# Attention of the second block placed between the weight pieces of the q, k, v and gate products

**Trace summary.** One profiled execution on the slowest core, in us unless ns is written; L12 is line 12 of the kernel. 1 busy time (PEld: TensorE's weight loads), 2 busy tenths in 40 slices (PEclk: granted clock), 3 DMA queues, 4 the chain that ended last, 5 costly groups with the idle time before them and its releaser, 6 DMA issues.

```text
span 2417.0 us, 40559 instructions
## 1 busy us (share of the span) xinstructions
PE 2044.4 (85%) x16952; PEld 1557.2 (64%) x16952; DVE 995.0 (41%) x1899; ACT 753.2 (31%) x1323; POOL 7.2 (0%) x16
## 2 busy tenths in 40 slices
PE   5999988989897889756665657989999989798998
PEld 4777764545443667634444435868889878688997
DVE  3245541312221545401010104566566654756665
ACT  3234320000000535200000004465454444754444
POOL 0000000000000000000000000000000000000000
PEclk8999999999999989888788888999999999899999
DMA  9568059999999611499999997513554545055440
GB/s 399 234 271 346 36 206 427 427 428 428 427 427 427 264 65 76 188 428 426 427 425 427 426 427 310 197 70 140 193 185 180 187 162 180 31 181 211 174 174 18
DMA packets 45585, 643.95 MB, mean 266 GB/s; under 512 B 5169, under 2 KB 5441, under 8 KB 6497
## 3 DMA queue, kind: packets, MB, share of 16 engines
q1 hardware_dynamic: 44352, 637.14, 64.8%
q0 software_dynamic: 1056, 4.23, 0.5%
HBM read 640.30 MB, written 1.05 MB: 265 GB/s over the span
## 4 chain that ended last, share of the span: by engine, by line
PE 61%; DMA 30%; DVE 4%; issue 2%; ACT 2%; SPq 0%; DVEq 0%; ACTq 0%
PE bank L844 57%; DMA ring<-in_stream 30%; PE bank L852 4%; ACT arena L1469 0%; DVE tokens_low L1937 0%; ACT arena L1624 0%; DVE arena L2479 0%; ACT arena L1790 0%; ACT weights_high L1469 0%; DVE arena L2405 0%; DVE arena L2421 0%; DVE arena L2433 0%; ACT arena L1501 0%; DVE arena L2429 0%; DVE x L1988 0%
## 5 line engine op out<-in xcount | busy, mean ns | idle before, releaser
L844 PE MATMUL bank<-ring,arena 128*32 128x128 f32 (+3 forms) x7736 | 623.6, 383 | 226.7 <-DMA ring<-in_stream 223.8
L844 PEld LDWEIGHTS bank<-ring,arena 128*32 128x32 f32 (+1 forms) x7736 | 365.2, 135 | 457.2 <-DMA ring<-in_stream 285.6
L2335 DVE TENSOR_TENSOR weights_low<-ring,weights_high 128x1024 fp32r<-128x1024 f32 (+2 forms) x288 | 343.3, 1195 | 295.0 <-ACT weights_high L1469 292.9
L1469 ACT ACTIVATE weights_high<-ring 128x1024 fp32r<-128x1024 f32 (+2 forms) x288 | 298.6, 1038 | 340.7 <-PE bank L844 338.5
L1469 ACT ACTIVATE arena<-bank 128x512 f32<-128x512 f32 (+5 forms) x287 | 124.8, 460 | 415.4 <-PE bank L852 303.7
L844 PE MATMUL bank<-weights_high,tokens_high 128*128 128x512 f32 (+2 forms) x576 | 220.3, 383 | 7.7 <-DVE tokens_low L2335 5.5
L844 PE MATMUL bank<-arena 128*128 128x128 f32 (+7 forms) x1292 | 213.0, 345 | 11.5 <-DVE arena L2103 4.8
L844 PE MATMUL bank<-weights_low,tokens_high 128*128 128x512 f32 (+2 forms) x576 | 219.6, 381 | 0.0
L844 PE MATMUL bank<-weights_high,tokens_low 128*128 128x512 f32 (+2 forms) x576 | 219.4, 381 | 0.0
L2093 DVE TENSOR_TENSOR arena<-arena,bank 128x256 f32<-128x256 f32 (+1 forms) x64 | 22.7, 355 | 456.7 <-PE bank L844 456.7
L1594 ACT ACTIVATE arena<-bank 128x256 f32<-128x256 f32 (+1 forms) x64 | 21.2, 331 | 589.1 <-PE bank L844 589.1
(11 more groups left out here) (191 smaller groups left out, 2386.3 us busy)
## 6 DMA issues: line engine op xcount, KB each, us to landing
ring<-in_stream SPq DMA_DIRECT2D x302, 2048.0 KB, 23.2
x<-in_x_in SPq DMA_DIRECT2D x1, 2048.0 KB, 10.2
arena<-in_od_pack POOLq DMA_DIRECT2D x1, 1024.0 KB, 12.9
arena<-in_gains POOLq DMA_DIRECT2D x2, 512.0 KB, 5.9
out<-arena SPq DMA_DIRECT2D x1, 1024.0 KB, 4.0
arena<-in_b_masks POOLq DMA_DIRECT2D x1, 896.0 KB, 11.4
arena<-in_ev_pack POOLq DMA_DIRECT2D x1, 582.0 KB, 10.8
arena<-in_ev_pack POOLq DMA_DIRECT2D x1, 512.0 KB, 9.0
```

What stands on the lines that cost most here:

```text
L844: ins = pe.matmul(o, lhsT, rhs, start=start, stop=stop)
L1469: ins = act.activation(o, i, ACT.Copy)
L2335: dve.tensor_tensor(dst, whole, high.bitcast(F32), ALU.subtract).then_inc(sig, 1)
```

**Old kernel.**

| | before |
|---|---|
| median time | 2417.84 us |
| profiled execution's own time | 2419.2 us |
| span in the profile | 2417.0 us |
| PE busy | 2044.4 us (85%) |
| DVE busy | 995.0 us (41%) |
| ACT busy | 753.2 us (31%) |
| mean granted TensorE clock | 0.936 |
| moved by DMA | 643.95 MB, 266 GB/s on average |
| chain that ended last, by engine | PE 61%, DMA 30%, DVE 4%, issue 2%, ACT 2% |

**Reference program.**

```python
def hybrid_layer(x, norm_mix, w_in, w_out_a, w_out_b, w_out_c, w_o, norm_mlp, w_up, w_down, pos):
    h = rmsnorm(x, norm_mix)
    proj = h @ w_in                       # 1024 x (3*1536 + 3*1024)
    q, k, v = heads(proj[..., :1536]), heads(proj[..., 1536:3072]), heads(proj[..., 3072:4608])
    gates = jax.nn.sigmoid(proj[..., 4608:]).reshape(B, S, 3, D)
    q, k = partial_rope(first 18 of 24 heads of q, k)
    o_a = dilated_mixture(q[:, :12], k[:, :12], v[:, :12])              # softmax over 3 groups of heads
    o_b = moba_attention(q[:, 12:18], k[:, 12:18], v[:, 12:18])         # causal softmax at this length
    o_c = stick_breaking_attention(q[:, 18:], k[:, 18:], v[:, 18:])
    merged = gates[:, :, 0] * (o_a @ w_out_a) + gates[:, :, 1] * (o_b @ w_out_b) + gates[:, :, 2] * (o_c @ w_out_c)
    x = x + merged @ w_o
    h = rmsnorm(x, norm_mlp)
    return x + jnp.square(jax.nn.relu(h @ w_up)) @ w_down
```

**Patch.**

- The attention's steps are put behind numbered weight pieces of the q, k, v and gate products (`ATT_EVENTS`). The nine chunks come in the order third 2 of q, k, v, then third 1, then third 0, so that eight heads of each are there early; ACT and DVE have their parts of each step at fixed distances behind it.
- The products use PSUM banks 0 to 3 in this stretch, the attention banks 4 to 7.
- The second block streams through four ring slots; the other two hold v, scores and weights of the attention. The tokens' split form thus stays where it is, and is not made a second time.
- In `up`, the weights' high part meets the tokens' high and low parts in one matmul of 512 columns, where there were two of 256; ACT copies the half from the low part out, DVE adds it to the other half, then applies relu and square in one instruction.
- The loop over the two layers is written out on PE, ACT and DVE.

```diff
...
+QKV_ORDER = (2, 5, 8, 1, 4, 0, 3, 7, 6)
+AB_UNITS = [("B", 2, None), ("B", 0, None), ("B", 1, None), ("A", 0, 1), ("A", 0, 0), ("A", 1, 1), ("A", 1, 0)]
 C_PAIRS = 3
+B8, B6, B7, A0_LATE, A0_EARLY, A1_LATE, A1_EARLY = range(7)
+
+ATT_EVENTS = {
+    6: [("qkT", 0, 2)], 10: [("qkT", 1, 2)], 12: [("c", "s", 0)], 13: [("c", "s", 1)], 14: [("c", "s", 2)], 15: [("ab", "s", B8)],
+    18: [("qkT", 0, 1), ("ab", "t", B8)], 20: [("c", "c", 0)], 21: [("c", "c", 1), ("ab", "o", B8)], 22: [("qkT", 1, 1), ("c", "c", 2)],
+    23: [("c", "o", 0)], 24: [("c", "o", 1), ("ab", "s", B6)], 25: [("c", "o", 2), ("ab", "s", B7)], 26: [("qkT", 0, 0)],
+    27: [("ab", "t", B6)], 28: [("ab", "t", B7)], 30: [("qkT", 1, 0)], 33: [("ab", "s", A0_LATE)],
+    34: [("ab", "s", A0_EARLY), ("ab", "o", B6)], 35: [("ab", "o", B7)], 36: [("ab", "t", A0_LATE)], 37: [("ab", "s", A1_LATE)],
+    38: [("ab", "t", A0_EARLY), ("ab", "o", A0_LATE)], 39: [("ab", "s", A1_EARLY), ("ab", "o", A0_EARLY)], 40: [("ab", "t", A1_LATE)],
+    42: [("ab", "t", A1_EARLY), ("ab", "o", A1_LATE)], 43: [("ab", "o", A1_EARLY)],
+}
+ATT_END = 48
+LOGS_AT, GATES_LATE, SPLIT_AT = 17, 41, 44
...
+ATT_ACT = after_events({("qkT", "turn"): [(0, "columns")], ("c", "s"): [(1, "c_exp")], ("c", "c"): [(1, "c_weights")],
+                        ("c", "o"): [(0, "c_out")], ("ab", "s"): [(1, "exp")], ("ab", "t"): [(0, "turned")], ("ab", "o"): [(0, "out")]})
+ATT_DVE = after_events({("qkT", "turn"): [(0, "columns")], ("c", "s"): [(0, "c_scores")], ("c", "c"): [(0, "c_sums")],
+                        ("ab", "s"): [(0, "max"), (2, "divide")]})
+ATT_ACT.setdefault(LOGS_AT, []).extend(("c_ln", None, j) for j in range(C_PAIRS))
+for j in range(C_PAIRS):
+    ATT_DVE.setdefault(LOGS_AT + 1 + j, []).append(("c_softplus", None, j))
+for at in (ATT_ACT, ATT_DVE):
+    for n in range(2):
+        at.setdefault(SPLIT_AT + n, []).append(("split", None, n))
...
+ALL_BANKS, GEMM_BANKS, ATT_BANKS = range(BANKS), range(0, 4), range(4, 8)
...
+B2_SLOTS = (2, 3, 0, 1)
...
+def slot_of(n):
+
+    return n % SLOTS if n < B2_FIRST else B2_SLOTS[(n - B2_FIRST) % len(B2_SLOTS)]
+
+def loads_of(n):
+
+    if n < B2_FIRST:
+        return n // SLOTS + 1
+    return len(range(slot_of(n), B2_FIRST, SLOTS)) + (n - B2_FIRST) // len(B2_SLOTS) + 1
...
+        spare_ring = ring[:, len(B2_SLOTS):SLOTS, :].rearrange("p a b -> p (a b)")
...
+        b2_v = spare(SPARE_V, TT, B2_W)
...
+            for n in range(B2_FIRST, N_CHUNKS):
+                s = slot_of(n)
+                sp.wait_ge(slot_free[s], loads_of(n) - 1)
+                sp.dma_start(ring[:, s, :], stream[n]).then_inc(slot_loaded[s], 16)
...
-            with pe.Fori(0, B2_LAYERS) as i:
-                b.lap = i * LAP["b2"]
-                state["chunk_lap"] = i * CHUNK_LAP["b2"]
+            for i in range(B2_LAYERS):
+                b.layer = i
...
-                for which, kind, u in b2_schedule(B2_ATT_LAGS):
-                    (softmax_pair if which == "ab" else stick_pair)(kind, u)
+                def attention_after(name, k, m):
+                    for which, kind, u in ATT_EVENTS.get(PIECE_AT[name, k, m], ()):
+                        (columns if which == "qkT" else softmax_pair if which == "ab" else stick_pair)(kind, u)
+
+                for c in QKV_ORDER:
+                    for t in range(TT):
+                        b.vacant("qkv", (c, t))
+                    for m in range(PIECES_PER_CHUNK):
+                        if c == QKV_ORDER[0]:
+                            for k in (2 * m, 2 * m + 1):
+                                b.drained("nmix", k)
+                        by_tokens("qkv", c, m, a_hi, a_lo, lambda kt, t: (c, t), whole, 512)
+                        attention_after("qkv", c, m)
                 for c in range(2):
                     for k in range(3):
                         for t in range(TT):
                             b.vacant("merge", (c, "gate", k, t))
                         for m in range(PIECES_PER_CHUNK):
-                            if c == 0 and k == 0:
-                                pe.wait_ge(sem("a_lo"), i * 4 + TOKEN_ORDER.index(m) + 1)
                             by_tokens("merge", 4 * c + k, m, a_hi, a_lo, lambda kt, t: (c, "gate", k, t), whole, 512)
+                            attention_after("merge", 4 * c + k, m)
...
                 def up(j):
 
                     for m in range(PIECES_PER_CHUNK):
-                        n, half = m // 2, m % 2
-                        if half == 0:
-                            b.vacant("up", (j, n))
-                        o = bank("up", (j, n))[:, half * SEQ:(half + 1) * SEQ]
-                        split_piece("up", j, m, [(a_hi[:, k, :], a_lo[:, k, :], k, slice(0, P), o, k == 0, k == KD - 1,
-                                                  ("up", (j, n)) if half and k == KD - 1 else None) for k in range(KD)])
+                        b.vacant("up", (j, m))
+                        o = bank("up", (j, m))
+                        pe.wait_ge(sem("w_lo"), i * len(PIECES) + PIECE_AT["up", j, m] + 1)
+                        _, wh, wl = piece_of("up", j, m)
+                        for k in range(KD):
+                            if (j, m) == (0, 0):
+                                b.drained("nmlp", k)
+                            if k < KD - 1:
+                                mm(o[:, :], wh[:, k, :], a_both[:, :, k, :], k == 0, False)
+                            mm(o[:, 0:SEQ], wl[:, k, :], a_hi[:, k, :], False, False)
+                        mm(o[:, :], wh[:, KD - 1, :], a_both[:, :, KD - 1, :], False, True, fills("up", (j, m)))
+                    used("up", j)
...
-                            act.activation(b2_sq[:, n, :], bank("up", (k, n))[:, :], ACT.Relu).then_inc(frees("up", (k, n)), 1)
+                            if k:
+                                b.drained("up", (k - 1, n))
+                            copy(b2_part[:, n, :], bank("up", (k, n))[:, SEQ:2 * SEQ], sem("b2_part"))
...
-                def keep_tokens(pair):
-
-                    for k in (2 * pair, 2 * pair + 1):
-                        b.drained("nmix", k)
-                    at = slice(2 * pair, 2 * pair + 2)
-                    dve.tensor_tensor(b2_ht[:, at, :], a_hi[:, at, :].bitcast(F32), a_lo[:, at, :].bitcast(F32), ALU.add)\
-                        .then_inc(sem("b2_tokens"), 1)
-
-                def rope2(wh, t):
...
+                    elif what == "late" and name == "qkv" and k < 6:
+                        rope2(k // 3, k % 3)
+                    elif what == "att":
+                        for event in ATT_DVE.get(k, ()):
+                            attention(*event)
...
                     elif what == "out" and name == "up":
+                        if k:
+
+                            dve.wait_ge(sem("b2_hidden"), i * (2 * N_FF) + 2 * k)
+                        for m in range(PIECES_PER_CHUNK):
+                            o = bank("up", (k, m))
+                            dve.wait_ge(sem("b2_part"), i * (N_FF * PIECES_PER_CHUNK) + k * PIECES_PER_CHUNK + m + 1)
+                            dve.tensor_tensor(b2_sq[:, m // 2, m % 2 * SEQ:(m % 2 + 1) * SEQ], o[:, 0:SEQ], b2_part[:, m, :], ALU.add)\
+                                .then_inc(frees("up", (k, m)), 1)
                         for n in range(2):
-                            b.drained("up", (k, n))
-                            dve.tensor_tensor(b2_sq[:, n, :], b2_sq[:, n, :], b2_sq[:, n, :], ALU.mult).then_inc(sem("b2_squared"), 1)
+                            b.drained("up", (k, 2 * n + 1))
+                            dve.scalar_tensor_tensor(out=b2_sq[:, n, :], in0=b2_sq[:, n, :], scalar=0.0, in1=b2_sq[:, n, :],
+                                                     op0=ALU.max, op1=ALU.mult).then_inc(sem("b2_squared"), 1)
...
```

More of the change, by code:

```diff
@@ new lines, with after_events @@
+ATT_END = 48
+LOGS_AT, GATES_LATE, SPLIT_AT = 17, 41, 44
+def after_events(kinds):
+    out = {}
+    for piece, events in ATT_EVENTS.items():
+        for which, name, u in events:
+            for lag, what in kinds.get((which, name if which != "qkT" else "turn"), ()):
+                out.setdefault(piece + lag, []).append((what, name, u))
+    return out
+ATT_ACT = after_events({("qkT", "turn"): [(0, "columns")], ("c", "s"): [(1, "c_exp")], ("c", "c"): [(1, "c_weights")],
+                        ("c", "o"): [(0, "c_out")], ("ab", "s"): [(1, "exp")], ("ab", "t"): [(0, "turned")], ("ab", "o"): [(0, "out")]})
@@ L174, in ev_schedule @@
     assert not left
[L178 to L191, removed]
 def b2_tickets(which, name, u):
+    if which == "qkT":
+        return [(name, u, n) for n in range(2)]
     if which == "c":
@@ L306, in _tickets @@
                 stage("moe" + L, [(g, e, k) for k in (("a0", "b0", "a1") if what == "head" else ("t0", "b1") if what == "body" else ("y", "t1"))])
-    first = n
+    before = list(turns)
+    at[ALL_BANKS] = 0
     norm("nmix")
[L309 to L313, removed]
```

(159 more changed lines are left out.)

365 lines of the change are left out of this document (131 added, 234 removed).

**Effect.** Faster: a run takes 1.4% less time than it did.

The kernel after took 2383.88 us, the median of four runs (2383.1 to 2385.73); the kernel before took 2418.37 us beside it. The ratio is 0.9861, with a 95% interval of 0.9844 to 0.9878. The change saved about 34 us; the two profiled executions differ by 2417.0 - 2381.6 = 35.4 us.

The account below looks back on a forecast made before the run. TensorE was taken to set the second block's time wherever weight products run, except in the attention, where it waits for DVE and ACT. Sum: 2417.8 - 32 (waits) - 8 (`up`) + 6 (new waits) = 2384 us, range 2366 to 2402.

Parts of the forecast that it names:

- the large term: Second block's attention: products put into TensorE's waits save 16 us a layer, 32 us in two.
- The main cause, waits filled with products: Attention: TensorE runs products while softmax and stick-breaking steps of DVE and ACT proceed; 32 us saved in two layers.
- the forecast's 11.2: TensorE's waits in one layer's attention that should go: 7.1 + 3.1 + 1.0 = 11.2 us.
- 5 without rows of its own: Attention: estimated 5 us more a layer from dips of the clock and tails of short dependent matmuls.
- The up products: `up`: full-width matmuls cut each chunk from 11.4 to 10.9 us, 0.5 us each, 8 us over sixteen chunks.
- The additions of VectorE: `up`: DVE, at 64 of 100 us, gets about 2 us a chunk of additions and stays under the bound.
- New waits: Attention: late softmax steps hold up the next piece's split on DVE and ACT, costing 6 us in all.
- four ring slots were enough: Second block's weight stream: four ring slots should do, at 210 GB/s drawn.
- The forecast's way to slower: DVE falls behind in about 37 pieces, TensorE waits 0.8 us more each: 60 us lost, about 2435 us; slower, chance 0.04.

**Why the prediction was right in its sum, and where its terms were not.**

The forecast was 2384 us, the measurement 2383.88 us. The closeness is partly luck: the large term was right as a net sum, and of the small ones one was too large, one was missing and one was put down to the wrong place.

**The main cause, waits filled with products: right.** The forecast was that 11.2 us of waits and about 5 us of low clock and short dependent matmuls go in each layer, 32 us in all. The stretch from the first q, k, v product to the first output projection went from 189.5 to 172.4 us in layer 1 and from 187.5 to 172.1 us in layer 2: 32.4 us. With only the softmax and stick-breaking steps moved back to one place behind the q, k, v products, and all else of the rewrite kept, the kernel took 2432.02 us instead of 2383.88, and the two stretches were 49.0 us longer in the profiled executions, of 51.4 in all. So it is their place that makes the time, and not what else the rewrite leaves out. That kernel is also 15 us slower than the kernel before; whether this comes from the order of the bunched steps or from the four PSUM banks that they have instead of eight is open. So 49 us is what bunching the steps costs in this rewrite; against the kernel before, the two stretches gained 32.4 us.

**How the 32.4 us are made up: near the forecast, with an offset that it lacked.** In layer 1, TensorE's time outside the products fell from 54.2 to 35.0 us. Of these 19.3 us, 13.1 were waits (the forecast's 11.2, and 1.9 for the second split of the tokens, which was left out), and 6.2 are attention matmuls that take less time, where the forecast had put 5 without rows of its own. The clock can explain the larger part of the 6.2: the 54 us window of the attention had a granted clock of 0.91, which is about 10 us at half clock and so, as an estimate, at most 5 us lost; it is 1.00 in the stretch where the steps lie after. What gives the rest is not shown. Against it, the products themselves take 2.2 us more (137.5 against 135.2 us). This was not forecast. A piece of 12 matmuls that stands between two attention steps takes 2.84 to 2.99 us, where 12 x 0.227 = 2.72 us is its undisturbed time; the steps stand in 27 places of a layer, which comes to about 5 us. The products of before lost 2.9 us at their start and 1.8 us behind the attention, mostly to the low clock, and the products after 1.9 us at their start alone. In layer 2 it is 20.0 us less outside and 4.7 us more inside. So the forecast of 32 us stands for a gain of 39.3 us and a cost of 6.9 us that it didn't have: that the two come to 32.4 is in part luck.

**The clock.** In the kernel before, matmuls of 512 columns followed each other at 0.43 us from the start of the second block's products (1482.0 us) until 1487.7 us, and at 0.227 us from 1488.1 us on: the levels of 1.2 and 2.4 GHz. The Trainium skill, "TensorE: Matmul & The Clock Gate", section "What's actually happening", says that a gate passes half of the clock's pulses or all of them, by how busy the array has just been. The traces agree: the granted clock was 0.91 in the attention before, with TensorE busy for 41.0 of 54 us, 0.80 with the steps in one place, busy for 40.6 of 59, and 1.00 in the kernel after, busy for all of 140 us.

**The up products: the mechanism right, the size not.** The forecast was that one matmul of 512 columns is cheaper than two of 256, by 0.5 us a chunk and 8 us in all. Measured were 0.24 us a chunk (11.51 to 11.27 us), and 2.8 us over both layers between the kernel before and after; with the old up put back alone into the kernel after, the chunk took 11.51 us again, and the two layers 4.1 us more. This is the term of the sum that was mis-sized. The forecast priced a matmul of 512 columns at 0.222 us by the count of records in a window, and one of 256 at 0.119. Such a count takes in matmuls that only reach into the window: of the 90 in 20 us, 88 start there. The timeline gives 0.227 and 0.120 us start to start, so that 32 of each make 11.1 us and a gain of 0.4. The mixed sequence itself takes 11.27, so another 0.17 us is lost in it, for a reason that no run shows. The additions of VectorE did stay under the bound: its busy time in an up and a down chunk rose from 14.5 to 15.7 us, of 22.2, where 2 us more had been forecast.

**The written-out loop: left out of the forecast.** The profile before has 3.4 us of VectorE and 2.0 us of TensorE at the layer change that wait for nothing it shows. They went with the loop: 11.9 us between the two layers' products became 8.3. The kernel before with only its loop written out, and with it the gains' address fixed ahead, took 2412.75 us against 2417.42 (by the interval, a gain of 2.4 to 6.8 us).

**New waits: 6 us forecast in the attention, none there, 5.6 elsewhere.** The fear was that late softmax steps hold up the weight splits of ACT and VectorE. In the attention's stretch TensorE has no wait at all, with VectorE at 85.7 of 140 us busy, and four ring slots were enough, as forecast. The actual loss is one semaphore wait set too early: VectorE waits for the masks ahead of the block's first weight split. With that wait at its first use the idle time before the first product fell from 7.8 to 2.2 us, and the kernel took 2378.95 us. The number was about right, the cause was wrong. The forecast's way to slower, 0.8 us more in each of about 37 pieces, did not happen; its own terms give 2417.8 - 32 - 8 + 60 = 2438 us and not 2435, and the steps stand behind 27 pieces.

**The sum, as measured.** In the two profiled executions: -32.4 (places, net of the 6.9 us that the products take more) - 2.8 (up) - 3.6 (loop) + 5.4 (masks) - 0.5 (merge and second norm) - 1.5 (first block) = -35.4 us. The first block's code works the same way in both kernels; it ended 4.6 us earlier still in the kernel with the old up (1459.70 us), so 1.5 us of it is within what such a stretch moves from run to run.

**What to carry to other kernels.**

Where one engine is full in the products and waits in a chain of short dependent steps, sum its waits in that stage and add what the clock loses there: here 39.3 us of waits and slower matmuls went in two layers when independent work was placed between the steps, and cutting the work up for it cost 6.9 us. The steps of one unit stood one to eight pieces of about 2.8 us apart, and no partner ran late; bunched in one place, on the same four banks, they left 18.4 us of idle time in a layer. How close they may come was not tried. When a program is rearranged, look at every semaphore wait that moved: a wait ahead of a loop of unrelated work binds all of it to a late transfer. Idle time marked issue at a loop's turn is a cost of its own; here writing out the two-pass loop gave back 3.6 us.

**What was not expected of the hardware.**

- At the turn of a two-pass loop VectorE stood still for 3.4 us and TensorE for 2.0 us, with no other work that hid it: 3.7 us on the path. The Trainium skill, "Advanced Engine Details and Errata", section "Control Flow Timing", gives about 51 ns for a branch and about 108 ns for a compare and branch, so the branch alone doesn't make it. In this trace VectorE's compare and branch at 1940.64 us took 0.07 us, and its next instruction came at 1944.49 us. The runs show that the gap goes with the loop, and that packets of the queues that bring instructions fall at 1941.7 and 1942.7 us, in VectorE's idle time, and at 1947.7 and 1948.4 us, around the start of TensorE's; with the loop written out there are none at the layer change. Such packets also fall in stretches where TensorE is busy throughout, so they don't show a stall by themselves. That the code is loaded again at the turn is likely from this, but no run tried it.
- Matmuls of 512 columns on the rounded float32 parts follow each other at 0.227 us at the full clock, and those of 256 at 0.120 us. The Trainium skill, "TensorE: Matmul & The Clock Gate", section "Wait — 56ns, not 53.3ns?", has 215.7 ns from start to start for back-to-back matmuls of 512 columns at the full clock; here it is 5% more, and the measurement decides. Twice the 256-column time is 0.240, so the wide form saves only 0.013 us for each pair.
- A piece of 12 product matmuls that stands between short float32 matmuls takes about 0.2 us more than undisturbed (2.9 against 2.72 us), even with no wait in between and at a granted clock of 1.00.
